# Reordering the first weight slots and the small loads at the head of a diffusion-step kernel

### What is the reference?

```python
def ada_modulation(cond, w, b):
    mod = jax.nn.silu(cond) @ w + b
    mod = mod.reshape(mod.shape[:-1] + (6, D_MODEL))
    return [mod[..., j, :][..., None, :] for j in range(6)]

def modulate(x, shift, scale):
    return x * (1 + scale) + shift

def even_project(h, w_in):
    b, length, _ = h.shape
    splits = [NAT_WIDTH, 2 * NAT_WIDTH, 3 * NAT_WIDTH,
              3 * NAT_WIDTH + DIFF_WIDTH, 3 * NAT_WIDTH + 2 * DIFF_WIDTH]
    nq, nk, nv, dq, dk, dv = jnp.split(h @ w_in, splits, axis=-1)
...
def diff_lambda(lam_p, layer):
    lam_init = 0.8 - 0.6 * math.exp(-0.3 * layer)
    lp = lam_p.astype(F32)
    lam = jnp.exp(jnp.sum(lp[0] * lp[1])) - jnp.exp(jnp.sum(lp[2] * lp[3])) + lam_init
    return lam, lam_init
...
def reference(...):
    ...
        mp = ada_modulation(c_ctx, ada_w[layer], ada_b[layer])
        ms = ada_modulation(c, ada_w[layer], ada_b[layer])
        hp = modulate(xp, mp[0], mp[1])
        hs = modulate(xs, ms[0], ms[1])
        ...
            op, (nk, nv, dk, dv) = even_mixer_context(hp, w_in_even[i], w_out_even[i], diff_lam[i],
                                                      diff_subln[i], layer)
```

### Which lines change?

Three things move.

- The order of positions 3 to 6 becomes ada job 2, ada job 3, ada job 4, E1 (before: E1, ada job 2, ada job 3, ada job 4). The constants stay behind position 4. TensorE now runs the first half of projections 0 and 1 only ahead of the second half of the modulation; projections 2 and 3 (those of E1) are run whole, later. A single idle matmul (`spin(1)`) stands after the columns of jobs 2 and 3.
- The seven small loads wait for position 0 instead of position 7.
- The two lambda dot products on VectorE and their exponential on ScalarE come directly after the modulation, instead of inside and after the projections.

```diff
-EIN_AT = (2, 3) + tuple(EIN0 + 2 * q for q in range(2, 6))
+EIN_AT = (2,) + tuple(EIN0 + 2 * q for q in range(1, 6))
 ADA_BLOCKS = (2, 0, 3, 1) + tuple(range(4, 24))
-ADA_SLOTS = ([0, 1, 4, 5, 6] + [EIN0 + 2 * q + 1 for q in range(1, 6)] + [EIN0 + 12 + q for q in range(3)]
+ADA_SLOTS = ([0, 1, 3, 4] + [EIN0 + 2 * q + 1 for q in range(6)] + [EIN0 + 12 + q for q in range(3)]
...
             project(0, 0, 4)
+            ada_rows(pe, 2, bank[6])
             project(1, 0, 4)
-            ada_rows(pe, 2, bank[6])
-            project(2, 0, 4)
             ada_rows(pe, 3, bank[7])
             for job in (2, 3):
                 ada_columns(pe, job, bank[4 + job])
-            project(3, 0, 4)
+            spin(1)
             pe.wait_ge(S("x_mod"), 4)
             pe.wait_ge(S("ident_or_y"), 16)
...
-                project(n, 4 if n < 4 else 0, KC)
+                project(n, 4 if n < 2 else 0, KC)
...
             log_exp_table(act)
+            act.wait_ge(S("lam_dots"), 1)
+            act.activation(lam_w[:, 0:2], lam_w[:, 0:2], ACT.Exp).then_inc(S("lam_exp"), 1)
             for n in range(12):
...
-            act.wait_ge(S("lam_dots"), 1)
-            act.activation(lam_w[:, 0:2], lam_w[:, 0:2], ACT.Exp).then_inc(S("lam_exp"), 1)
             ada_copy(act, ADA_PROJ - 1, bank[6])
...
+            dve.wait_ge(S("even_in"), 112)
+            lamp = lam_p.rearrange("p (a b n) -> p a b n", a=2, b=2)
+            ch.link(dve.tensor_tensor(rope_1[:, 0:128].rearrange("p (a n) -> p a n", a=2), lamp[:, :, 0], lamp[:, :, 1], ALU.mult))
+            dve.tensor_reduce(lam_w[:, 0:2], rope_1[:, 0:128].rearrange("p (a n) -> p a n", a=2), AX, ALU.add).then_inc(S("lam_dots"), 1)
             for q in range(6):
                 if q >= 1:
                     ada_store(dve, ADA_FIRST + q - 1, bank[6])
                 if q not in (3, 4):
                     continue
-                if q == 3:
-                    dve.wait_ge(S("even_in"), 112)
-                    lamp = lam_p.rearrange("p (a b n) -> p a b n", a=2, b=2)
-                    ch.link(dve.tensor_tensor(rope_1[:, 0:128].rearrange("p (a n) -> p a n", a=2), lamp[:, :, 0], lamp[:, :, 1], ALU.mult))
-                    dve.tensor_reduce(lam_w[:, 0:2], rope_1[:, 0:128].rearrange("p (a n) -> p a n", a=2), AX, ALU.add).then_inc(S("lam_dots"), 1)
-                    dve.wait_ge(S("lam_dots"), 1)
...
             pool.dma_start(act_t[:, :, :], x_t).then_inc(S("x_in"), 16)
-            pool.wait_ge(slot_full[1], 32)
+            pool.wait_ge(slot_full[0], 16)
             for dst, src in ((nkc, nat_kc), (nvc, nat_vc), (dkc, diff_kc), (dvc, diff_vc), (bias, nat_bias), (lam_p, lam_in), (even_c, even_consts)):
                 pool.dma_start(dst, src).then_inc(S("even_in"), 16)
```

### Where does the old version spend its time?

One profiled execution on the slowest core, in us unless ns is written; L12 is line 12 of the kernel. 1 busy time (PEld: TensorE's weight loads), 2 busy tenths in 40 slices (PEclk: granted clock), 3 DMA queues, 4 the chain that ended last, 5 costly groups with the idle time before them and its releaser, 6 DMA issues. The chain is left out here.

```text
span 1091.9 us, 13963 instructions
## 1 busy us (share of the span) xinstructions
PE 981.5 (90%) x5536; PEld 563.7 (52%) x5536; DVE 347.2 (32%) x820; ACT 217.5 (20%) x513; POOL 134.6 (12%) x149
## 2 busy tenths in 40 slices
PE   7899998898889797989999998898698989898996
PEld 3344466764333333337878677588585323333333
DVE  1001125248101010123343767668427410101014
ACT  2110145132101110113333411312103201011013
POOL 0010000000000000001000275675001000000000
PEclk9999989899999999999999999999798999999998
DMA  9889772164999999995755300212225599999991
GB/s 383 343 333 402 303 301 78 37 244 182 398 429 428 427 427 427 428 424 232 279 197 216 158 1 1 86 69 78 78 97 211 233 412 427 429 426 427 427 422 70
DMA packets 23307, 299.48 MB, mean 274 GB/s; under 512 B 2688, under 2 KB 2816, under 8 KB 5440
## 3 DMA queue, kind: packets, MB, share of 16 engines
q1 hardware_dynamic: 21744, 292.45, 65.3%
q0 software_dynamic: 1488, 6.03, 1.5%
HBM read 295.32 MB, written 3.15 MB: 273 GB/s over the span
## 5 line engine op out<-in xcount | busy, mean ns | idle before, releaser
L559 PE MATMUL bank<-ring,arena 128*32 128x512 f32 (+1 forms) x1216 | 200.2, 598 | 10.3 <-DMA ring<-slots 10.3
L559 PEld LDWEIGHTS bank<-ring,arena 128*32 128x32 f32 (+1 forms) x1216 | 61.2, 123 | 144.7 <-issue 132.7
L582 PE MATMUL bank<-ring,arena 128*32 128x512 f32 (+1 forms) x608 | 107.4, 629 | 27.7 <-DMA ring<-slots 22.2
L838 DVE TENSOR_TENSOR arena<-arena,bank 128x256 f32<-128x256 f32 x28 | 11.8, 421 | 301.0 <-ACT arena L667 301.0
L992 PE MATMUL bank<-act_t,ring 128*128 128x256 f32 x384 | 87.8, 382 | 2.0 <-DVE act_t L443 2.0
L1542 PE MATMUL bank<-ring,act_t 128*128 128x512 f32 x192 | 85.7, 599 | 0.3 <-ACT act_t L1702 0.3
L992 PEld LDWEIGHTS bank<-act_t,ring 128*128 128x128 f32 x384 | 71.1, 190 | 15.8 <-issue 4.2
L582 PEld LDWEIGHTS bank<-ring,arena 128*32 128x32 f32 (+1 forms) x608 | 29.9, 127 | 86.9 <-issue 70.1
L905 POOL COPY arena<-arena 128x512 f32 (+1 forms) x34 | 17.6, 517 | 385.0 <-PE bank L559 306.1
L922 PE MATMUL bank<-act_t,ring 128*128 128x256 f32 x256 | 61.5, 403 | 1.6 <-ACT act_t L1772 0.8
L1542 PEld LDWEIGHTS bank<-ring,act_t 128*128 128x128 f32 x192 | 35.4, 190 | 46.4 <-issue 45.3
(11 more groups left out here) (325 smaller groups left out, 1287.8 us busy)
## 6 DMA issues: line engine op xcount, KB each, us to landing
ring<-slots SPq DMA_DIRECT2D x136, 2048.0 KB, 12.8
ring<-slots SPq DMA_DIRECT2D x8, 512.0 KB, 10.5
cst<-consts SPq DMA_DIRECT2D x1, 1260.5 KB, 34.3
act_t<-x_t POOLq DMA_DIRECT2D x1, 1024.0 KB, 13.0
ring<-state POOLq DMA_DIRECT2D x1, 1024.0 KB, 5.2
out_st<-arena POOLq DMA_DIRECT2D x4, 256.0 KB, 3.9
out_y<-arena SPq DMA_DIRECT2D x4, 256.0 KB, 2.1
par<-params SPq DMA_DIRECT2D x1, 613.0 KB, 3.8
```

The lines of the kernel that those rows point to most:

```text
L559: last = pe.matmul(bk[to:to + wide, :], x[:, 4 * m + c, wide * e:wide * e + wide], w[:, c, 512 * t:512 * t + 512], start=(m == 0 and c == ...
L582: last = pe.matmul(bank[3][to:to + wide, :], ht[:, col + wide * e:col + wide * e + wide], w[:, f, 512 * t:512 * t + 512], start=(f == 0), ...
```

### How fast was the old version?

| | |
|---|---|
| time before, median of 3 runs | 1091.55 us (1090.74 to 1093.72) |
| the profiled execution's own time | 1093.72 us |
| its span in the profile | 1091.9 us |
| granted TensorE clock, mean | 0.969 |
| PE busy | 981.5 us (90%) |
| DVE, ACT, POOL busy | 347.2, 217.5, 134.6 us |
| DMA | 299.48 MB, mean 274 GB/s |

### What was predicted before the run?

The weight stream bounds the head to about 45 us, then TensorE. Second halves 4.8 us earlier with 7.1 us more work give +2.3 us; some 1 us lost to idling makes about +3: 1094.5 us, range 1090.3 to 1098.

### Faster or slower?

Slower: a run takes 0.76% more time than it did.

The kernel after takes 1098.63 us (median of 17, 1091.68 to 1107.63), the kernel before, timed beside it, 1090.4 us (median of 17, 1085.87 to 1105.95). The ratio is 1.0076, 95% interval 1.0047 to 1.0104: slower by 0.76%, or 8.3 us. The profiled execution of after took 1094.96 us itself (span 1093.2 us, mean granted clock 0.972), one of its quicker ones, while the traced execution of before (1093.72 us) was one of its slower ones, so the two spans must not be set against each other; the heads of the two traces can be.

What follows compares the result with a forecast made beforehand.

Steps and rivals of the forecast that it cites:

- The reorder brings the fourth adaLN block 7.9 us forward: Head: moving the block from position 5, behind the constants, to position 4 by itself brings it from 43.35 to 35.44 us.
- The small loads push it back by 4.4 us: Head: 1.84 MB leaving at about 15 us into the full stream delays later slots 4.4 us, position 4 to 39.8.
- The way to a faster time: Small loads barely delay the slots, modulation ends near 41.5 us, sum -2 us, 1089.5 us; chance of faster 0.1.
- 7.1 us of matmuls move behind the modulation: TensorE, head: first halves of projections 2 and 3 no longer fill the wait; 7.1 us more left to do afterwards.
- The modulation ends 5.9 us after the landing: Fourth adaLN slot's landing to modulation's end: 5.9 us, as before (43.35 to 49.27), so second halves begin at 45.7 us.
- Some 1 us of low clock ahead of the fourth adaLN block: TensorE idles longer ahead of position 3; job 2 and half a projection before position 4 lose some 1 us more.
- The second projection block lands in time: Weight stream: the second projection block should land about 53 us, just before it is wanted.
- the lambda work is off the path: The moved lambda work was said to be off the path; no time was given for it.
- The shift stays to the end: Behind the head, everything waits for TensorE or slots it frees, so the shift, estimated at +3 us, stays.

### Why was the prediction right in its direction and wrong in its size?

It was forecast that the kernel becomes 3 us slower, 1094.5 us with a range up to 1098. It measured 0.76% slower than before, 8.3 us, at 1098.63. That the early small loads and the lost filler eat the gain of the reorder was shown. Two terms of the sum were wrong: the time between the landing of the fourth adaLN block and the end of the modulation was mis-sized, because a collision of two engines was missed, and the low clock behind it was put at nothing.

**The main cause.** Moving the small loads to the head let GpSimd's add of the window to the bias (2.3 to 2.8 us) start at 41 to 43 us, on top of VectorE's half of the modulation, for which TensorE waits. One of VectorE's two operations takes 2.5 to 2.7 us instead of 0.69 in all three traces with the collision. With the add held back until the modulation was done, and nothing else changed, the kernel took 1.0008 of before (0.9985 to 1.0032) instead of 1.0076 (1.0047 to 1.0104), and 1.0072 (1.0024 to 1.0119) when the unchanged kernel after was timed again. The difference, 1.0076 against 1.0008, is 7.4 us, by the widths of the two intervals some 3.4 to 11.4 us (an estimate). What the traces show of it, collision and low clock together, is 3.1 to 4.2 us, at the lower edge.

The right direction is in part luck. Without the missed collision the same kernel measured 1.0008, with an interval that holds both no change and the forecast 3 us (0.27%).

Point by point ("the second halves" are the part of projections 0 and 1 that needs the second half of the modulated input; "the head" ends where the last adaLN rows of the projection stage begin):

- *The reorder brings the fourth adaLN block 7.9 us forward.* Right: with the reorder alone TensorE had it at 34.91 us instead of 43.35, 8.4 us earlier.
- *The small loads push it back by 4.4 us.* Right where they were moved alone: 43.35 became 47.85 us, 4.5 later, and the kernel took 1.0049 of before (1.0010 to 1.0088). In the full change they cost 1.8 to 4.3 us (landing at 36.75 to 39.16 in four traces, against 34.91 with the reorder alone). The forecast of 39.8 was a little too late. The way to a faster time that was named, small loads that barely delay the stream, did not come about.
- *7.1 us of matmuls move behind the modulation.* Right, and with the earlier modulation it makes the reorder alone a draw: 0.9985 of before (0.9952 to 1.0018), the head 0.98 us shorter.
- *The modulation ends 5.9 us after the landing.* This is the step that failed. It was taken from the trace of before, where GpSimd had nothing to do at that time. From landing to the start of the second halves after was 46.69 − 39.16 = 7.53 us, and in two more traces with the collision 7.74 and 7.75; without it 43.35 − 37.40 = 5.95 and 40.88 − 34.91 = 5.97. The collision costs 1.6 to 1.8 us on the path. The prediction moved the small loads and priced their bytes, and did not ask what starts when they land.
- *Some 1 us of low clock ahead of the fourth adaLN block.* It did not come: the rows of the third block, after 2.31 us of idle time, took 1.92 us, not the 3.35 they took in before. The low clock came one step later, behind the modulation, where the prediction had no term for it, and cost more: 9.53 us for records that take 7.13, 2.4 us. In the repeat of after it was 1.5 us, with the reorder alone 1.7, with the bias add held back none, and with four idle matmuls in the wait none. So it is neither bound to the collision nor certain. Both traces of the kernel after have it, behind waits of 2.76 and 2.97 us; whether these waits caused it there is made likely, not shown, by the one trace with the wait filled.
- *The second projection block lands in time; the lambda work is off the path.* Nothing in the traces speaks against it: TensorE reaches that block at 58.00 us without idle time, VectorE's two lambda operations (0.28 us each) came after the modulation, and the kernel with the bias add held back, which has the early lambda work, measured 1.0008.

The sum can be checked against the end of the head. "Second halves begin" is their start against before (in before, the last 16 of the 24 records that begin at 47.01 start at 47.01 + 10.55 / 3 = 50.53 us; for the small loads early alone the 24 records as a whole are compared, 51.51 − 47.01). To it come the 7.1 us moved behind and what the 16 records took above 7.13 us:

| kernel | second halves begin | + moved | + low clock | sum | end of the head, measured | whole kernel / before |
|---|---|---|---|---|---|---|
| after | −3.84 | 7.1 | 2.40 | +5.7 | +5.53 | 1.0076 |
| after, repeated | −6.04 | 7.1 | 1.51 | +2.6 | +2.44 | 1.0072 |
| after, four idle matmuls | −4.90 | 7.1 | 0 | +2.2 | +2.08 | 1.0034 |
| after, bias add held back | −7.18 | 7.1 | 0 | −0.1 | −0.20 | 1.0008 |
| reorder alone | −9.65 | 7.1 | 1.70 | −0.9 | −0.98 | 0.9985 |
| small loads early alone | +4.50 | 0 | 0 | +4.5 | +4.51 | 1.0049 |

The head is thus accounted for within 0.2 us, and by the whole time the kernels stand in roughly the same order. Each line is one execution, and the landing alone moves the second column by up to 2.4 us between them. *The shift stays to the end*, as the prediction said, can be seen in two traces: the last transposes in TensorE's timeline, here in before, in the repeat of after and with the small loads early alone,

```profile
1084.62 4.13 PE L1684 MATMUL bank<-cst,res 128*128 128x128 f32 x16 [2.48 <-ACT res L1784]
1088.07 4.17 PE L1683 MATMUL bank<-cst,res 128*128 128x128 f32 x16 [2.48 <-ACT res L1783]
1088.69 4.12 PE L1684 MATMUL bank<-cst,res 128*128 128x128 f32 x16 [2.47 <-ACT res L1784]
```

come 3.45 and 4.07 us later than in before, with heads 2.44 and 4.51 us longer. In the first trace of after it does not stay: the span is 1093.2 us against 1091.9, only 1.3 longer with a head 5.53 longer. TensorE's mean granted clock from 135 to 200 us was 0.93 in that execution and 0.89 in that of before, and the first transposes of the attention's output (192.33 us, 190.62 in before) were only 1.71 us late.

What stays open: the kernel after is 8.3 us slower as a median, and its two traces show 5.5 and 2.4 us in the head, where the prediction had some 3. The heads alone do not account for the miss. The traced executions (1094.96 and 1097.19 us) were quicker than the medians of their kernel (1098.63 and 1099.35), and the traced one of before (1093.72) slower than its median (1090.4), so the rest lies behind the head or in executions whose head was worse than these two. Over the executions of after that left a record, the longer ones have the lower mean granted clock: of 37, the 8 below 0.960 have a median of 1105.36 us, the 15 at 0.966 or more 1094.96. Which stage loses it there, and whether the collision sets it off, wasn't shown; with the bias add held back none of ten executions was longer than 1097.15 us, of the kernel after 20 of the 37 were.

On the collision, the Trainium skill, page "SBUF — State Buffer", section "Who interferes with whom", says that VectorE and GpSimd share one pair of SBUF ports as an exclusive lock, that a VectorE instruction with two SBUF inputs contends with a GpSimd instruction that reads SBUF, and that "Issue order, not op shape, decides who blocks". The traces agree: the modulation's multiply reads two SBUF tiles and ended at 45.91 us, 0.55 behind GpSimd's add that had begun 0.39 us ahead of it (43.02 + 2.34 = 45.36); where the multiply came first by 0.10 us (41.00, in the repeat), it took its 0.69 us, GpSimd's add took 2.79 instead of 2.34, and VectorE's next operation took 2.71. On the clock, the Trainium skill's page "TensorE: Matmul & The Clock Gate", Part 1, has two states, 1.2 and 2.4 GHz, chosen by how busy the engine has recently been; the 0.50 granted from 46 to 49 us in after, behind 16 matmuls of only two columns, one full idle matmul and 2.76 us of idle time, is the lower one.

### What carries over to other kernels?

When a load is moved earlier, follow what its landing releases, not only the bytes it adds: an operation on another engine that ran in an idle stretch before may now run beside a step that TensorE waits for. Take a latency from the profile of before only if the engines beside it will be as idle in the new place. A side job of GpSimd that would meet a critical VectorE step, and whose result is needed only later, can be held back with one wait, at no cost that showed here (1.0008 of before).

### What did the runs show of the hardware that was not expected?

- VectorE's tensor_tensor of 128x512 with both inputs in SBUF took 0.69 us alone and 2.50, 2.71 and 2.73 us beside a GpSimd tensor_tensor of 128x1024, which itself took 2.34 to 2.79; ScalarE's activations on the same tile at the same time stayed at 1.65 us.
- The clock behind a wait is not set by the length of the wait alone: after 1.19 us idle 16 records took 7.13 us at a granted clock of 1.00, after 1.20 us idle 8.83, with 0.72 and 0.71 granted from 40 to 43 and 43 to 46 us, each behind the same matmuls. Four idle matmuls (3.68 us) in place of one, with 0.41 us idle, left them at 7.13 in the one trace taken.
- The same stream of loads brought the fourth adaLN block at 36.75, 37.40, 37.88 and 39.16 us in four executions (not all on one chip: the first was on another than the next two), a spread of 2.4 us, as large as the effects that were looked for; kernels had to be compared from the landing on.
